# Ten of thirteen RMS norms per token instead of per matrix, with five unread matmuls in their waits

## The chip, the cores and the metric

The kernel runs on one core of a Trainium2 chip. The metric is the time of one execution on the device in microseconds, the median of three runs. TensorE is called PE in the rows (PEld is its loading of weights), VectorE DVE, ScalarE ACT, GpSimdE POOL.

## The reference

Two blocks one after the other on 256 tokens of width 1024, all in float32. The first has five feed-forward stages, a state-space mixer and a pooling mixer, with modulated RMS norms ahead of each; the second has two layers of a gated recurrence beside sparse attention, with a norm ahead of the projections and one behind the output product. What the change touches is the norm:

```
def rmsnorm(x, g):
    xf = x.astype(jnp.float32)
    y = xf * lax.rsqrt(jnp.mean(xf * xf, axis=-1, keepdims=True) + EPS)
    return (y * g.astype(jnp.float32)).astype(x.dtype)

def modulate(x, g, shift, scale):
    return rmsnorm(x, g) * (1 + scale) + shift
```

## The kernel before

Activations lie with the width on the partitions: `x` is 128 x 8 x 256, eight blocks of 128 features by 256 tokens. Weights stream from HBM in chunks of 1 MB through three slots of `raw` on SyncE's queue. ScalarE rounds each chunk to `w_hi` (L1288) and VectorE forms the rest, `w_lo` (L1721, `lo_at`). A product is then three one-pass matmuls, high by high, high by low and low by high (L630 to L632, or L683, L685, L688 where the blocks arrive one by one). The order of all work on every engine is written out by hand, with semaphores between engines.

A norm goes through the engines in this order. ScalarE squares the eight blocks of `x` into `scratch` (`squares`, L1301). TensorE's `norm` multiplies each by a 128 x 128 matrix of ones (L643), all eight into one bank, which leaves each token's sum in all 128 partitions. ScalarE's `root` takes the square root of 128 x 256 sums (L1309), VectorE's `recip` the reciprocal of 128 x 256 roots (L1731). VectorE's `apply` then makes, block by block, `scratch = src * scale * rstd` (L1747); ScalarE adds the shift and rounds to `u_hi` (L1316), and VectorE forms `u_lo` (L1752). TensorE's `first_products` (L683, L685, L688) starts on block k as its high half is there and takes its low half after that; 8 blocks by 6 records make 48.

Thirteen norms follow each other: `ctx_f0`, `lat_f0`, `ctx_ssd`, `lat_ssd`, `lat_f1`, `l1_f0`, `l1_pool`, `l1_f1`, `final`, `pre0`, `post0`, `pre1`, `post1`. Behind `final` VectorE scales `x` itself (L2174), and `pre0` squares the result. Behind `post0` and `post1` it scales `y_out` (L2429) and adds it to `x` (L2434), which `pre1` squares or the last transposes take (L1276). The last addition to `x` of a feed-forward stage is L1860.

Two float32 forms that the change puts into the norms stand elsewhere in this kernel: L1179 sums columns with `scratch` as the stationary operand and one column of ones as the moving one, and L1186 spreads a column over 128 partitions by a matmul with the identity. A float32 matmul leaves two records in the profile, a product of rounded operands one.

Of the kernel before, what the change touches and what calls it, by code (L numbers as in the profile page):

```python
# [30 lines left out]
ALU = mybir.AluOpType  # L31
ACT = mybir.ActivationFunctionType
AX = mybir.AxisListType

P = 128
T = 256
TT = T // P
D = 1024
KB = D // P
# [4 lines left out]
EPS = 1e-6  # L44
# [49 lines left out]
N = {name: i for i, name in enumerate(NORMS)}  # L94
SPLIT_NORMS = [n for n in NORMS if n not in ("final", "post0", "post1")]
NSP = {name: i for i, name in enumerate(SPLIT_NORMS)}
SCALED = [n for n in NORMS if n != "final"]
NSC = {name: i for i, name in enumerate(SCALED)}

# [73 lines left out]
def two_block_kernel(nc, a, out):  # L173

    ctx = ExitStack()
    with ctx:
# [15 lines left out]
        x = fixed("x", [P, KB, T])  # L192
# [4 lines left out]
        scratch = fixed("scratch", [P, KB, T])  # L197
        NCONST = P + 2 * T + P + 32 + 2 * T + 32 + ROT
        consts = fixed("consts", [P, NCONST])
        ones = fixed("ones", [P, P])  # L200
# [40 lines left out]
        rms = [over(f"rms{i}", [P, T], (60 + i) * KIB) for i in range(2)]  # L241
        rstd = [over(f"rstd{i}", [P, T], (62 + i) * KIB) for i in range(2)]
# [69 lines left out]
        y_out = over("y_out", [P, KB, T], 72 * KIB)  # L312
        x_out = over("x_out", [P, TT, D], 24 * KIB)

        ident = consts[:, 0:P]
# [11 lines left out]
        def col(name):  # L327

            tile, at, n = ROWS[name]
            return cols[:, tile * P + at:tile * P + at + n]  # L330

        bank = [ctx.enter_context(nc.psum_tensor(f"bank{i}", [P, 512], F32)) for i in range(8)]
# [4 lines left out]
        def make(*names):  # L337
            for name in names:
# [6 lines left out]
        make("hi_done", "chunk_used",  # L345
             "ada_half", "ada_done", "ada_rows", "ada_acc", "ada_turned", "mods_done", "silu_c",
             "cols_turned", "cols_done", "x_turned", "x_done",
             "squares", "stat_done", "root_done", "recip_done", "scaled", "u_hi_done", "u_done",
             "silu_done", "mult_done", "h_hi_done", "h_done", "y_done",
             "dve_step", "act_step")  # L350
        make("dt_taken", "dt_exp", "dt_cols", "tok_turned", "tok_done", "q_stored", 
# [12 lines left out]
        S = sem  # L364
# [262 lines left out]
        def _(pe):  # L627
# [10 lines left out]
            def norm(name, bk=3):  # L638

                n = N[name]  # L640
                for k in range(KB):
                    pe.wait_ge(S["squares"], KB * n + k + 1)
                    m = pe.matmul(bank[bk][:, 0:T], ones[:, :], scratch[:, k, :], start=k == 0, stop=k == KB - 1)  # L643
                m.then_inc(S["stat_done"], 1)

            def ada_sums(slots, loads, bk, by_half):

                for slot in slots:
                    pe.wait_ge(ada_in[slot], 16 * loads)
                for k in range(KB):  # L650
                    for blk in range(4):
                        strip = 32 * blk
                        at = 512 * (k % 4) + P * blk
                        w = (ada[slots[k // 4]][:, :, :].rearrange("p k n -> p (k n)")[:, at:at + P] if by_half else
                             ada[slots[blk // 2]][:, k, (blk % 2) * P:(blk % 2 + 1) * P])
                        m = pe.matmul(bank[bk][strip:strip + 32, 0:P], scv[:, k, :], w,  # L656
                                      start=k == 0, stop=k == KB - 1)
                    if k == KB // 2 - 1:
                        m.then_inc(S["ada_half"], 1)
                m.then_inc(S["ada_done"], 1)  # L660
# [144 lines left out]
            for t in range(ROW_TILES):  # L805
                n = P if t < ROW_TILES - 1 else LAST_ROWS
# [3 lines left out]
            for stream in range(2):  # L810
                for pr in range(KB // 2):
                    if stream:
                        pe.wait_ge(S["x_done"], pr + 1)
                    for kk in range(2):
                        for tile in range(TT):
                            k = 2 * pr + kk
                            m = pe.transpose(bank[4 + pr][:, kk * T + tile * P:kk * T + (tile + 1) * P],
                                             x_in[stream][:, tile, k * P:(k + 1) * P], ident)
# [14 lines left out]
            ffn(1, lambda: norm("ctx_ssd"))  # L833


            norm("lat_ssd")
            c0 = G["ssd_in"]
            take(c0)
            wh, wl = chunk(c0, KB, P)
            for k in range(KB):  # L840
                pe.wait_ge(S["u_done"], 8 * NSP["lat_ssd"] + k + 1)
                m = mm3(bank[2][:, :].rearrange("p (s t) -> p s t", s=2), wh[:, k, :], wl[:, k, :], both_hi[:, :, k, :],
                        both_lo[:, :, k, :], k == 0, k == KB - 1)
# [49 lines left out]
            for i in range(12):  # L893
# [3 lines left out]
                if i == 3:  # L897
# [3 lines left out]
                    for which, slab in enumerate((q_rows, dtt[0], dtt[5], dtt[6])):  # L901
                        for tile in range(TT):
                            at = (which * TT + tile) * 64
                            m = pe.transpose(bank[3][:, at:at + 64], slab[64:P, tile * P:(tile + 1) * P],
                                             ident[64:P, 64:P])
# [40 lines left out]
            for gd in range(2 * GROUPS):  # L946
# [8 lines left out]
                for h in range(EH):  # L955
                    if h % (EH // 2) == 0:
                        pe.wait_ge(S["m_done"], 2 * gd + h // (EH // 2) + 1)
                    for key, m_, parts in ((d, e_long[d], (0, 1)), (1 - d, e_short[d], (1 - d,))):
                        for lt in parts:
                            lhs = m_[:, h, lt * P:(lt + 1) * P] if m_ is e_long[d] else m_[:, h, :]  # L960
                            m = pe.matmul(bank[DIAG_BANKS[g % 2][lt]][:, h * HP:(h + 1) * HP], lhs,
                                          xl_tok[:, key, (g * EH + h) * HP:(g * EH + h + 1) * HP],
                                          start=d == 0 and h == 0 and m_ is e_long[d], stop=d == 1,
                                          skip_group_check=True)
# [3 lines left out]
            for u in range(INNER // P // 2):  # L968
# [7 lines left out]
                for kk in range(2):  # L976
                    for tile in range(TT):
                        k = 2 * u + kk
                        m = pe.transpose(bank[G_BANKS[u % 4]][:, kk * T + tile * P:kk * T + (tile + 1) * P],
                                         y[:, tile, k * P:(k + 1) * P], ident)  # L980
# [18 lines left out]
                        pe.wait_ge(S["x_done"], XD["ffn1"] + 2)  # L999
                    out_chunk(G["ssd_out"] + 2 * o + kh, o, kh, 5 + o % 3, g_hi, g_lo)  # L1000

            norm("lat_f1")
            ffn(2)
            norm("l1_f0")
            ffn(3)


            norm("l1_pool")
            c = G["pool"]
            take(c)  # L1010
            wh, wl = chunk(c, KB, 256)
# [8 lines left out]
                    m.then_inc(S["pool_first"], 1)  # L1020
            m.then_inc(S["chunk_used"], 1)
            pe.wait_ge(S["pool_in"], 16)
            pe.wait_ge(S["root_done"], N["l1_pool"] + 1)
            for g in range(len(WINDOWS)):
                pe.wait_ge(S["pool_kept"], g + 1)
                for db in range(2):
# [1 line left out]
                        m = pe.matmul(bank[g][:, db * T:(db + 1) * T], pq[:, tile, g, db * P:(db + 1) * P],  # L1028
                                      pool_m[:, 2 * g + tile, :], start=tile == 0, stop=tile == TT - 1)
                m.then_inc(S["pool_done"], 1)  # L1030
            norm("l1_f1", 4)
            ffn(4)
            norm("final")


            def level(l, i):
# [104 lines left out]

            pe.wait_ge(S["w2_in"], 64)
            for l in range(DEPTH):
                norm(f"pre{l}")
                g = G[f"proj{l}"]
                kept = NP_ * l
                for i, (_c, n, tok) in enumerate(PROJ):
                    if i >= 3:
                        pe.wait_ge(S["proj_kept"], kept + i - 2)
                    if tok:  # L1150
                        m = project_tokens(g + i, 4 + i % 3, n, u_hi, u_lo)
# [21 lines left out]
                    if i == AV_AT + 1:  # L1173
# [3 lines left out]
                        for un in range(H2 * TT):  # L1177
                            h, tile = un // TT, un % TT
# [82 lines left out]
                for o in range(4):  # L1261
                    for kh in range(2):
# [4 lines left out]
                        if o == 3 and kh == 0:  # L1267
                            pe.wait_ge(S["squares"], 8 * N[f"post{l}"] + 2)
                        out_chunk(G[f"out{l}"] + 2 * o + kh, o, kh, o % 3, fin_hi, fin_lo)
                norm(f"post{l}")  # L1270

            pe.wait_ge(S["x_done"], XD["out1"])
            for tile in range(TT):
# [8 lines left out]
        def _(act):  # L1282
# [23 lines left out]
            def root(name, bk=3):  # L1306
                n = N[name]
                act.wait_ge(S["stat_done"], n + 1)
                nc.scalar.activation(rms[n % 2][:, :], bank[bk][:, 0:T], ACT.Sqrt, bias=EPS, scale=1.0 / D)\  # L1309
                    .then_inc(S["root_done"], 1)  # L1310

            def rounded(name, dst, shift):
# [218 lines left out]
                nc.scalar.activation(pq[:, :, g, :], bank[4 + g][:, :].rearrange("p (t n) -> p t n", t=TT), ACT.Copy)\  # L1531
                    .then_inc(S["pool_kept"], 1)
            squares("l1_f1", x, after("pool"))
            root("l1_f1", 4)
            rounded("l1_f1", u_hi, shifted(1, 2, 0))
            ffn(4)
            squares("final", x, after("ffn4"))
# [171 lines left out]
        def _(ve):  # L1709
# [18 lines left out]
            def recip(name):  # L1728
                n = N[name]
                ve.wait_ge(S["root_done"], n + 1)  # L1730
                ve.reciprocal(rstd[n % 2][:, :], rms[n % 2][:, :]).then_inc(S["recip_done"], 1)  # L1731

            def modulation(l, s, v):

# [6 lines left out]

            def apply(name, src, scale, shift, dst_hi, dst_lo):

                ve.wait_ge(S["recip_done"], N[name] + 1)
                for k in range(KB + 1):
                    if k < KB:
                        ve.scalar_tensor_tensor(scratch[:, k, :], src[:, k, :], scale[:, k:k + 1],  # L1747
                                                rstd[N[name] % 2][:, :], ALU.mult, ALU.mult).then_inc(S["scaled"], 1)
                    if k:
                        b = k - 1  # L1750
                        ve.wait_ge(S["u_hi_done"], 8 * NSP[name] + k)
                        ve.scalar_tensor_tensor(dst_lo[:, b, :], scratch[:, b, :], shift(b),  # L1752
                                                dst_hi[:, b, :].bitcast(F32), ALU.add, ALU.subtract)\
                            .then_inc(S["u_done"], 1)
# [272 lines left out]
            n = 0  # L2027
# [141 lines left out]
            apply("l1_f1", x, mod_a, shifted(1, 2, 0), u_hi, u_lo)  # L2169
            ffn(4)  # L2170
            recip("final")
            ve.wait_ge(S["recip_done"], N["final"] + 1)
            for k in range(KB):
                ve.scalar_tensor_tensor(x[:, k, :], x[:, k, :], col("final_g")[:, k:k + 1], rstd[N["final"] % 2][:, :],  # L2174
                                        ALU.mult, ALU.mult).then_inc(S["x_done"], 1)


# [61 lines left out]
            for l in range(DEPTH):  # L2239
# [183 lines left out]
                    lo_at(c0 + i + 3)  # L2423
                recip(f"post{l}")
                n = N[f"post{l}"]
                ve.wait_ge(S["recip_done"], n + 1)
                for k in range(KB + 1):
                    if k < KB:
                        ve.scalar_tensor_tensor(scratch[:, k, :], y_out[:, k, :],  # L2429
                                                col("post")[:, 8 * l + k:8 * l + k + 1], rstd[n % 2][:, :],  # L2430
                                                ALU.mult, ALU.mult).then_inc(S["scaled"], 1)
                    if k:
                        ve.wait_ge(S["scaled"], 8 * NSC[f"post{l}"] + k)
                        ve.tensor_tensor(x[:, k - 1, :], x[:, k - 1, :], scratch[:, k - 1, :], ALU.add)\  # L2434
                            .then_inc(S["x_done"], 1)
# [27 lines left out]
```

## Time and profile before

| what | value |
|---|---|
| median of three runs | 2298.45 us (2296.09 to 2300.96) |
| the profiled execution | 2299.87 us |
| its span, first to last instruction | 2298.2 us |
| PE, PEld busy | 2137.4 us, 2017.5 us |
| DVE, ACT, POOL busy | 1469.2 us, 989.6 us, 174.3 us |
| mean granted TensorE clock | 0.941 |

The span is one execution as the hardware profiler saw it. Busy time is the union of an engine's instructions. The granted clock is the share of 2.4 GHz that TensorE had in a stretch, 1.00 or 0.50 (1.2 GHz); over a longer stretch it is their mean.

### The profile page before, as it was taken

How to read it: one execution, taken by the hardware profiler on the slowest of the kernel's cores; microseconds unless marked ns; L12 is line 12 of the kernel's file. 1: busy time of each engine (PE TensorE's matmuls, PEld its weight loads, DVE VectorE, ACT ScalarE, POOL GpSimd, SP SyncE). 2: the span in 40 equal slices, each digit the busy share in tenths (PEclk: the TensorE clock that was granted, in tenths of full speed). 3: DMA queues.
4: the chain of work that ended last, by engine and by line, in shares of the span. 5: the costliest groups of instructions: out<-in, count | busy, mean ns of one | idle time of the engine just before them, and what ended most of it. 6: DMA issues, size and time to landing. Idle time of an engine off the chain costs nothing.

```text
span 2298.2 us, 38375 instructions
## 1 busy us (share of the span) xinstructions
PE 2137.4 (93%) x16231; PEld 2017.5 (88%) x16231; DVE 1469.2 (64%) x1814; ACT 989.6 (43%) x1115; POOL 174.3 (8%) x153
## 2 busy tenths in 40 slices
PE   5999999989979899999999899899998989899887
PEld 4999999977749899999999899899997689899867
DVE  4547777788789957777545644547765444775543
ACT  3433455443325534334334433454445345444532
POOL 1000000000010000000000000003210000321000
PEclk9999999999988799999999999989998799899878
DMA  8678688733223357886655355535344044434401
GB/s 322 244 270 288 213 281 284 273 94 110 74 92 129 111 171 246 289 296 204 214 187 183 99 183 182 165 110 162 115 120 138 1 129 129 147 113 122 135 1 56
DMA packets 270792, 383.84 MB, mean 167 GB/s; under 512 B 8441, under 2 KB 230727, under 8 KB 270679
## 3 DMA queue, kind: packets, MB, share of 16 engines
q1 hardware_dynamic: 246983, 293.59, 39.5%
q0 software_dynamic: 22288, 85.02, 10.3%
q10 hardware_dynamic: 1408, 3.59, 0.4%
q8 instruction: 88, 1.44, 0.3%
q14 instruction: 25, 0.20, 0.0%
HBM read 381.06 MB, written 1.11 MB: 166 GB/s over the span
## 4 chain that ended last, share of the span: by engine, by line
PE 80%; DVE 13%; ACT 4%; issue 2%; DMA 0%; SPq 0%; DVEq 0%; ACTq 0%
PE bank L630 21%; PE bank L631 21%; PE bank L632 21%; PE bank L1057 3%; DVE w_hl L1721 2%; PE bank L643 2%; ACT w_hl L1288 1%; DVE e_long L2060 1%; DVE rstd L1731 1%; DVE e_long L2078 1%; PE bank L671 1%; DVE conv_acc L2009 1%; PE bank L1104 1%; PE bank L656 1%; PE bank L683 1%
## 5 line engine op out<-in xcount | busy, mean ns | idle before, releaser
L1721 DVE TENSOR_TENSOR w_hl<-raw,w_hl 128x2048 fp32r<-128x2048 f32 (+1 forms) x281 | 641.1, 2283 | 438.6 <-ACT w_hl L1288 438.3
L1288 ACT ACTIVATE w_hl<-raw 128x2048 fp32r<-128x2048 f32 (+1 forms) x281 | 531.9, 1893 | 220.8 <-PE bank L632 216.6
L630 PE MATMUL bank<-u_hl,w_hl 128*128 128x256 f32 x2080 | 596.5, 287 | 0.0
L631 PE MATMUL bank<-u_hl,w_hl 128*128 128x256 f32 x2080 | 592.6, 285 | 0.0
L632 PE MATMUL bank<-u_hl,w_hl 128*128 128x256 f32 x2080 | 592.2, 285 | 0.0
L630 PEld LDWEIGHTS bank<-u_hl,w_hl 128*128 128x128 f32 x2080 | 403.3, 194 | 10.1 <-issue 8.4
L631 PEld LDWEIGHTS bank<-u_hl,w_hl 128*128 128x128 f32 x2080 | 403.2, 194 | 0.0
L632 PEld LDWEIGHTS bank<-u_hl,w_hl 128*128 128x128 f32 x2080 | 403.1, 194 | 0.0
L630 PE MATMUL bank<-h_hi,w_hl 128*128 128x256 f32 x800 | 226.0, 282 | 2.3 <-DVE h_lo L1810 2.3
L631 PE MATMUL bank<-h_lo,w_hl 128*128 128x256 f32 x800 | 225.4, 282 | 0.0
L632 PE MATMUL bank<-h_hi,w_hl 128*128 128x256 f32 x800 | 225.2, 281 | 0.0
L630 PEld LDWEIGHTS bank<-h_hi,w_hl 128*128 128x128 f32 x800 | 150.8, 188 | 3.7 <-DVE h_lo L1810 2.5
L631 PEld LDWEIGHTS bank<-h_lo,w_hl 128*128 128x128 f32 x800 | 150.8, 189 | 0.0
L632 PEld LDWEIGHTS bank<-h_hi,w_hl 128*128 128x128 f32 x800 | 150.6, 188 | 0.0
L1786 DVE SCALAR_TENSOR_TENSOR ada_acc<-ada,silu_c,ada_acc 128x512 f32<-128x512 f32 x182 | 136.7, 751 | 5.8
L1336 ACT ACTIVATE h_hi<-h_full 128x512 fp32r<-128x512 f32 x50 | 31.6, 632 | 236.7 <-DVE h_full L1808 236.7
L630 PE MATMUL bank<-uc_hl,w_hl 128*128 128x256 f32 x336 | 97.2, 289 | 5.3 <-DVE w_hl L1721 5.3
L519 POOL DMA_DIRECT2D ada<-in_ada_w x64 | 48.0, 750 | 710.7 <-DVE ada_acc L1786 465.3
L1808 DVE TENSOR_TENSOR h_full<-h_silu,bank 128x512 f32<-128x512 f32 x55 | 37.8, 687 | 92.9 <-PE bank L632 92.9
L632 PE MATMUL bank<-uc_hl,w_hl 128*128 128x256 f32 x336 | 96.2, 286 | 0.0
L631 PE MATMUL bank<-uc_hl,w_hl 128*128 128x256 f32 x336 | 96.2, 286 | 0.0
L630 PE MATMUL bank<-w_hl,u_hl 128*128 128x256 f32 (+1 forms) x240 | 71.9, 300 | 16.5 <-DVE w_hl L1721 11.7
(373 smaller groups left out, 4106.7 us busy)
## 6 DMA issues: line engine op xcount, KB each, us to landing
ada<-in_ada_w POOLq DMA_DIRECT2D x72, 1024.0 KB, 6.9
raw<-in_w_in SPq DMA_DIRECT2D x60, 1024.0 KB, 5.2
raw<-in_ffn_w_gate SPq DMA_DIRECT2D x55, 1024.0 KB, 7.2
raw<-in_ffn_w_up SPq DMA_DIRECT2D x55, 1024.0 KB, 5.4
raw<-in_ffn_w_down SPq DMA_DIRECT2D x55, 1024.0 KB, 5.0
raw<-in_ssd_w_in SPq DMA_DIRECT2D x20, 1024.0 KB, 5.3
raw<-in_w_out SPq DMA_DIRECT2D x16, 1024.0 KB, 5.2
raw<-in_ssd_w_out SPq DMA_DIRECT2D x8, 1024.0 KB, 5.1
```

Source lines behind the costliest of these rows:

```text
L519: pool.dma_start(ada[half][:, :, :].rearrange("p k n -> p (k n)").rearrange("p (k n) -> p k n", n=512), src).then_inc(ada_in[half], 16)
L630: pe.matmul(out_, wh, xh, start=start, stop=False, skip_group_check=True)
L631: pe.matmul(out_, wh, xl, start=False, stop=False, skip_group_check=True)
L632: return pe.matmul(out_, wl, xh, start=False, stop=stop, skip_group_check=True)
L643: m = pe.matmul(bank[bk][:, 0:T], ones[:, :], scratch[:, k, :], start=k == 0, stop=k == KB - 1)
L656: m = pe.matmul(bank[bk][strip:strip + 32, 0:P], scv[:, k, :], w, start=k == 0, stop=k == KB - 1)
L1057: m = pe.matmul(bank[un // 4][:, (un % 4) * P:(un % 4 + 1) * P], ka[:, h, t], qa[:, h, t], start=True, stop=True)
L1288: nc.scalar.activation(whi[slot][:, 0:n], raw[slot][:, 0:n], ACT.Copy).then_inc(S["hi_done"], 1)
L1336: nc.scalar.activation(to[:, :, :].rearrange("p k t -> p (k t)"), hf[:, :], ACT.Copy)\
L1721: ve.tensor_tensor(wlo[slot][:, 0:n], raw[slot][:, 0:n], whi[slot][:, 0:n].bitcast(F32), ALU.subtract)\
L1786: m = ve.scalar_tensor_tensor(ada_acc[:, :], w, scv[:, k, 0:1], ada_acc[:, :], ALU.mult, ALU.add)
L1808: ve.tensor_tensor(hf[:, :], hs[:, :], bank[1][:, :], ALU.mult).then_inc(S["mult_done"], 1)
```

## The change

Ten norms (all but the first three) are made per token. TensorE's `norm_by_token` takes the squares as the stationary operand and one column of ones as the moving one, so that the sums of 256 tokens are two columns of 128 partitions. Root and reciprocal work on those two columns. A second step of TensorE spreads the reciprocals over the partitions, into columns 256 to 511 of the same bank, and VectorE's scaling reads them there, as its first operand, with `src` as the last. `keep_warm` multiplies the identity by 256 columns of constants into a bank that nobody reads: twice between the sums and the wait for the reciprocals, three times behind the spreading. A wait for a root ahead of the pooling matmuls is dropped.

```
+BY_TOKEN = {"lat_ssd": 3, "lat_f1": 3, "l1_f0": 3, "l1_pool": 3, "l1_f1": 4, "final": 3, "pre0": 2, "post0": 3,
+            "pre1": 2, "post1": 3}
+            def keep_warm(name, count):
+                b = bank[3 if BY_TOKEN[name] == 2 else 2]
+                for i in range(count):
+                    pe.matmul(b[:, 0:T], ident, consts[:, P:P + T], start=True, stop=True)
+
+            def norm_by_token(name):
+                n, b = N[name], bank[BY_TOKEN[name]]
+                for k in range(KB):
+                    pe.wait_ge(S["squares"], KB * n + k + 1)
+                    for tile in range(TT):
+                        m = pe.matmul(b[:, tile:tile + 1], scratch[:, k, tile * P:(tile + 1) * P], ones[:, 0:1],
+                                      start=k == 0 and tile == 0, stop=k == KB - 1, skip_group_check=True)
+                m.then_inc(S["stat_done"], 1)
+                keep_warm(name, 2)
+                pe.wait_ge(S["recip_done"], n + 1)
+                for tile in range(TT):
+                    m = pe.matmul(b[:, T + tile * P:T + (tile + 1) * P],
+                                  rstd[n % 2][:, tile:tile + 1].to_broadcast([P, P]), ident, start=True, stop=True)
+                m.then_inc(S["rstd_spread"], 1)
+                keep_warm(name, 3)
...
-            norm("lat_ssd")
+            norm_by_token("lat_ssd")
...
-            pe.wait_ge(S["root_done"], N["l1_pool"] + 1)
...
-                nc.scalar.activation(rms[n % 2][:, :], bank[bk][:, 0:T], ACT.Sqrt, bias=EPS, scale=1.0 / D)\
+                c = slice(0, TT if name in BY_TOKEN else T)
+                nc.scalar.activation(rms[n % 2][:, c], bank[BY_TOKEN.get(name, bk)][:, c], ACT.Sqrt, bias=EPS, scale=1.0 / D)\
...
-                ve.reciprocal(rstd[n % 2][:, :], rms[n % 2][:, :]).then_inc(S["recip_done"], 1)
+                c = slice(0, TT if name in BY_TOKEN else T)
+                ve.reciprocal(rstd[n % 2][:, c], rms[n % 2][:, c]).then_inc(S["recip_done"], 1)
+            def spread(name):
+                if name not in BY_TOKEN:
+                    ve.wait_ge(S["recip_done"], N[name] + 1)
+                    return rstd[N[name] % 2][:, :]
+                ve.wait_ge(S["rstd_spread"], NBT[name] + 1)
+                return bank[BY_TOKEN[name]][:, T:2 * T]
...
-                        ve.scalar_tensor_tensor(scratch[:, k, :], src[:, k, :], scale[:, k:k + 1],
-                                                rstd[N[name] % 2][:, :], ALU.mult, ALU.mult).then_inc(S["scaled"], 1)
+                        ve.scalar_tensor_tensor(scratch[:, k, :], r, scale[:, k:k + 1], src[:, k, :],
+                                                ALU.mult, ALU.mult).then_inc(S["scaled"], 1)
```

The other nine norms' lines change as `lat_ssd`'s does, and the scalings behind `final`, `post0` and `post1` as the one in `apply`.

## Rows read from the trace of the kernel before

**Rows 1.** the page, TensorE's busy time, and its granted clock in 40 slices of the span

```profile
PE 2137.4 (93%) x16231; PEld 2017.5 (88%) x16231; DVE 1469.2 (64%) x1814; ACT 989.6 (43%) x1115; POOL 174.3 (8%) x153
...
PEclk9999999999988799999999999989998799899878
```

**Rows 2.** groups of a norm by line: count, duration ns min/median/max, starts, forms

```profile
L643 PE MATMUL bank<-scratch,ones x208: 377/379/794, 24.1 to 2280.9; 128*128 128x256 f32 x104
...
L1309 ACT ACTIVATE rms<-bank x13: 383/383/384, 27.7 to 2281.3; 128x256 f32<-128x256 f32 x13
...
L1731 DVE RECIPROCAL rstd<-rms x13: 1753/1753/1754, 28.2 to 2281.7; 128x256 f32<-128x256 f32 x13
```

**Rows 3.** timeline of `final` and `pre0`: start us, us, engine, line, operation, count, idle before

```profile
1481.46 3.23 DVE L1860 SCALAR_TENSOR_TENSOR x<-bank,gate,x 128x256 f32<-128x256 f32 x8
...
1482.54 3.63 PE L643 MATMUL bank<-scratch,ones 128*128 128x256 f32 x16
1486.21 0.38 ACT L1309 ACTIVATE rms<-bank 128x256 f32<-128x256 f32 x1 [1.07 <-PE bank L643]
...
1486.63 1.75 DVE L1731 RECIPROCAL rstd<-rms 128x256 f32<-128x256 f32 x1 [1.94 <-ACT rms L1309]
1488.42 3.26 DVE L2174 SCALAR_TENSOR_TENSOR x<-x,cols,rstd 128x256 f32<-128x256 f32 x8
...
1494.17 6.47 PE L643 MATMUL bank<-scratch,ones 128*128 128x256 f32 x16 [8.00 <-ACT scratch L1301]
...
1502.96 0.88 DVE L1747 SCALAR_TENSOR_TENSOR scratch<-x,cols,rstd 128x256 f32<-128x256 f32 x2
...
1504.13 0.55 PE L683 MATMUL bank<-u_hl,w_hl 128*128 128x256 f32 x1 [3.48 <-ACT u_hl L1316]
...
1505.61 0.48 DVE L1752 SCALAR_TENSOR_TENSOR u_hl<-scratch,zero_col,u_hl 128x256 fp32r<-128x256 f32 x1
...
1506.40 0.48 DVE L1752 SCALAR_TENSOR_TENSOR u_hl<-scratch,zero_col,u_hl 128x256 fp32r<-128x256 f32 x1
```

**Rows 4.** timeline, TensorE: the first products behind `lat_f1`, `l1_f1`, `pre0`

```profile
859.43 0.55 PE L683 MATMUL bank<-u_hl,w_hl 128*128 128x256 f32 x1 [3.48 <-ACT u_hl L1316]
...
867.43 0.40 PE L688 MATMUL bank<-u_hl,w_hl 128*128 128x256 f32 x2
...
1291.62 0.55 PE L683 MATMUL bank<-u_hl,w_hl 128*128 128x256 f32 x1 [3.48 <-ACT u_hl L1316]
...
1298.71 0.40 PE L688 MATMUL bank<-u_hl,w_hl 128*128 128x256 f32 x2
...
1512.31 0.40 PE L688 MATMUL bank<-u_hl,w_hl 128*128 128x256 f32 x2
```

**Rows 5.** windows behind `lat_f1` and `l1_f1`: stretch, length, busy (count) by engine, clock, DMA

```profile
858.20:864.90 6.70, 5.46 (x25) 5.50 (x26) 6.30 (x17) 4.14 (x9) 0.00 (x0) 0.50 0.83 337
1291.60:1295.00 3.40, 3.38 (x16) 3.40 (x17) 3.40 (x9) 2.00 (x5) 0.00 (x0) 0.50 0.02 5
```

**Rows 6.** L1179's one-column matmuls on the timeline, then two windows at low clock

```profile
1726.13 4.66 PE L1179 MATMUL bank<-ones,scratch 128*128 128x1 f32 x32
...
2127.82 3.68 PE L1179 MATMUL bank<-ones,scratch 128*128 128x1 f32 x32
...
1728.60:1730.70 2.10, 2.10 (x11) 2.10 (x10) 0.50 0.00 0
...
2131.30:2134.60 3.30, 3.30 (x17) 3.30 (x17) 1.60 (x2) 1.89 (x3) 0.00 (x0) 0.50 0.15 16
```

**Rows 7.** L643 in a window at low clock; L1186, L1599 and L2224 by line or timeline

```profile
1496.00:1499.80 3.80, 3.80 (x10) 3.03 (x9) 0.50 0.00 0
...
1738.55 3.73 PE L1186 MATMUL bank<-consts,small 128*128 128x128 f32 x32
...
L1599 ACT ACTIVATE small<-bank x2: 183/184/184, 1730.8 to 2131.7; 128x16 f32<-128x16 f32 x2
...
L2224 DVE RECIPROCAL soft_sums<-soft_sums x1: 203/203/203, 1492.4 to 1492.4; 128x8 f32<-128x8 f32 x1
```

More of the change, by code:

```diff
@@ L96 @@
 NSP = {name: i for i, name in enumerate(SPLIT_NORMS)}
+BY_TOKEN = {"lat_ssd": 3, "lat_f1": 3, "l1_f0": 3, "l1_pool": 3, "l1_f1": 4, "final": 3, "pre0": 2, "post0": 3,
+            "pre1": 2, "post1": 3}
+NBT = {name: i for i, name in enumerate(BY_TOKEN)}
 SCALED = [n for n in NORMS if n != "final"]
@@ L347, in two_block_kernel @@
              "cols_turned", "cols_done", "x_turned", "x_done",
-             "squares", "stat_done", "root_done", "recip_done", "scaled", "u_hi_done", "u_done",
+             "squares", "stat_done", "root_done", "recip_done", "rstd_spread", "scaled", "u_hi_done", "u_done",
              "silu_done", "mult_done", "h_hi_done", "h_done", "y_done",
@@ L1000, in _ @@
                     out_chunk(G["ssd_out"] + 2 * o + kh, o, kh, 5 + o % 3, g_hi, g_lo)
-            norm("lat_f1")
+            norm_by_token("lat_f1")
             ffn(2)
-            norm("l1_f0")
+            norm_by_token("l1_f0")
             ffn(3)
-            norm("l1_pool")
+            norm_by_token("l1_pool")
             c = G["pool"]
@@ L1030, in _ @@
                 m.then_inc(S["pool_done"], 1)
-            norm("l1_f1", 4)
+            norm_by_token("l1_f1")
             ffn(4)
-            norm("final")
+            norm_by_token("final")
             def level(l, i):
@@ L1143, in _ @@
             for l in range(DEPTH):
-                norm(f"pre{l}")
+                norm_by_token(f"pre{l}")
                 g = G[f"proj{l}"]
@@ L1269, in _ @@
                         out_chunk(G[f"out{l}"] + 2 * o + kh, o, kh, o % 3, fin_hi, fin_lo)
-                norm(f"post{l}")
+                norm_by_token(f"post{l}")
             pe.wait_ge(S["x_done"], XD["out1"])
@@ L1533, in _ @@
             squares("l1_f1", x, after("pool"))
-            root("l1_f1", 4)
+            root("l1_f1")
             rounded("l1_f1", u_hi, shifted(1, 2, 0))
@@ L1742, in apply @@
             def apply(name, src, scale, shift, dst_hi, dst_lo):
-                ve.wait_ge(S["recip_done"], N[name] + 1)
+                r = spread(name)
                 for k in range(KB + 1):
                     if k < KB:
-                        ve.scalar_tensor_tensor(scratch[:, k, :], src[:, k, :], scale[:, k:k + 1],
-                                                rstd[N[name] % 2][:, :], ALU.mult, ALU.mult).then_inc(S["scaled"], 1)
+                        ve.scalar_tensor_tensor(scratch[:, k, :], r, scale[:, k:k + 1], src[:, k, :],
+                                                ALU.mult, ALU.mult).then_inc(S["scaled"], 1)
                     if k:
@@ L2171, in _ @@
             recip("final")
-            ve.wait_ge(S["recip_done"], N["final"] + 1)
+            r = spread("final")
             for k in range(KB):
-                ve.scalar_tensor_tensor(x[:, k, :], x[:, k, :], col("final_g")[:, k:k + 1], rstd[N["final"] % 2][:, :],
+                ve.scalar_tensor_tensor(x[:, k, :], r, col("final_g")[:, k:k + 1], x[:, k, :],
                                         ALU.mult, ALU.mult).then_inc(S["x_done"], 1)
@@ L2425, in _ @@
                 n = N[f"post{l}"]
-                ve.wait_ge(S["recip_done"], n + 1)
+                r = spread(f"post{l}")
                 for k in range(KB + 1):
                     if k < KB:
-                        ve.scalar_tensor_tensor(scratch[:, k, :], y_out[:, k, :],
-                                                col("post")[:, 8 * l + k:8 * l + k + 1], rstd[n % 2][:, :],
-                                                ALU.mult, ALU.mult).then_inc(S["scaled"], 1)
+                        ve.scalar_tensor_tensor(scratch[:, k, :], r, col("post")[:, 8 * l + k:8 * l + k + 1],
+                                                y_out[:, k, :], ALU.mult, ALU.mult).then_inc(S["scaled"], 1)
                     if k:
```

## The prediction

> **What bounds the kernel now.** I read the page first: TensorE holds 93% of the span, and the granted clock dips in places [rows 1]. The dips matter more than the busy share, so I next looked where they are. The norms: thirteen reciprocals of 1.75 us stand in the trace, ten of them in norms that the change touches, and nothing else of size is in a norm but the column sums and a 0.38 us root [rows 2]. The timeline around two norms shows the chain [rows 3]: sums 1482.54 to 1486.17, root, reciprocal, first scaling at 1488.42, so 2.25 us from the sums' end (call that moment E) to the first scaling. In a norm followed by matmuls the first product starts 1.17 us after the first scaling (1502.96 to 1504.13), so TensorE idles 3.4 us. The reader should see that VectorE, ScalarE and TensorE wait for each other there and nothing hides it: norms are on the path that sets the end.
>
> Then the product stage behind a norm (48 records of L683, L685 and L688), from its first product to its end: 859.43 to 867.83, 8.4 us; 1291.62 to 1299.11, 7.5 us; 1504.13 to 1512.71, 8.6 us [rows 3, 4]. All five such stages take 8.4, 8.5, 7.5, 8.6 and 7.5 us, mean 8.1. Why so long? VectorE hands over one block of eight per 0.79 us (its third low half starts at 1505.61, its fourth at 1506.40) [rows 3]. The eighth would start at 1506.40 + 4 x 0.79 = 1509.56 and be ready 7.1 us after the first scaling at 1502.96; with the last two records of TensorE the stage would end at 7.5 us. It ends at 1.17 + 8.1 = 9.3. The other 1.8 us are the clock: behind each of the ten norms it fell to 0.50 (1.2 GHz), for stretches of about 3.4 or 6.8 us, one of each shown [rows 5]. Before each fall TensorE had finished its sums and stood idle for 2 to 4 us.
>
> **The change, part by part.** All prices are per norm, against E of before; "full" is 2.4 GHz, "low" 1.2 GHz.
>
> *Column sums.* Sixteen records of 256 columns (3.63 us) become 32 records of one column, because now the squares are the stationary side. The trace has that form at L1179, 32 records twice: 3.68 us and 4.66 us [rows 6]. At full clock that is no change (+0.05). The second figure is dearer because the clock fell under it: 11 records in 2.10 us at 0.50, 0.21 each, against 0.11. In the other run the clock is 0.50 right behind it (2131.30 to 2134.60). So in both runs of 32 one-column records the clock went down during them or at their end, though PE counts as busy throughout. Bounds: +0.05 and +1.0, or 6.8 us when all are low; I take +0.45, about half way.
>
> *Root and reciprocal.* On two columns, not 256. Nearest rows: the root of 16 columns, 0.18 us, and a reciprocal of 8, 0.20 us [rows 7]. With three hand-overs of 0.04 to 0.05 the result is there at E + 0.5; the bounds, no cost at all and the 0.25 us reciprocal of 16, move this by 0.2 and it matters little, as the next term covers it.
>
> *Two unread matmuls.* Four records of 256 columns, (3.63 - 0.38) / 15 = 0.217 each full, 0.42 low (10 records, one of them cut, in 3.80 us) [rows 7]. They start 0.14 before E, as the last one-column record is some 0.25 long, and end at E + 0.73 full or E + 1.55 low. They are therefore the later of the two: the spreading waits 0.2 or 1.0 us for matmuls that nobody reads.
>
> *Spreading.* Two matmuls, four records of 128 columns: L1186 has the form, 32 in 3.73 us, 0.11 each [rows 7]; low 0.21, by the one-column rows [rows 6]. With the last one's tail, 0.6 full, 1.0 low. First scaling at E + 1.4 full, E + 2.6 low, against E + 2.25 now: 0.85 us earlier or 0.35 later.
>
> *Scaling from a bank.* VectorE reads the spread factor from a bank. Eight scalings with a bank operand took 3.23 us (L1860) and eight without 3.26 (L2174) [rows 3]: no cost. Bounds: nothing to 0.02 us each, 1.6 us over the 80.
>
> *Three unread matmuls.* Six records, 1.3 us full: TensorE is free at E + 2.5, and the first block is ready at E + 1.4 + 1.17 = 2.6, so they are hidden. Low, they run to E + 4.9 while the first block is ready at 3.8, and now lies at 3.4: products start 1.5 us later than before.
>
> *Waits.* In TensorE's queue everything behind the norm already waited for the scaled blocks, so the new wait for the reciprocal holds up nothing else. No DMA is added or moved. The removed wait for the root ahead of the pooling matmuls had long been met. Some 30 more records per norm change no queue that is on the path.
>
> *Products.* Where the clock is back before they start, they keep up with VectorE: end at E + 2.3 + 7.5 = 9.8. Where low lasts to about E + 6, products from E + 4.9 with four or five low records, the rest 0.12 each, end near 11.3. Middle 10.5; with the dearer sums 10.9. Before: 2.25 + 9.3 = 11.5. I take 0.65 us gained.
>
> *Sum.* Seven norms with products behind (`lat_ssd`, `lat_f1`, `l1_f0`, `l1_pool`, `l1_f1`, `pre0`, `pre1`): 7 x 0.65 = 4.6 gained. In `final`, `post0` and `post1` only the first scaling counts: -0.8 full, +0.8 low with the sums, taken as +0.3: 3 x 0.3 = 0.9 lost. `pre0` has its sums at low clock already (6.47 us) [rows 3] and would take 6.8: 0.3 lost. Net 3.4 us gained against the profiled execution's 2299.87: 2296.5. That execution is 1.4 us over the median of 2298.45, which would put it at 2295.1; part of the 1.4 is probably how the low stretches fell in it, and I take 2296.0 between the two.
>
> The trace shows the fall behind ten idle waits of before; the Trainium skill, "TensorE: Matmul & The Clock Gate", section "What's actually happening", says "the default state is throttled, and activity releases the throttle". By that rule alone matmuls put into the waits would hold the clock, the first rival below; the one-column rows are why I don't follow it all the way.
>
> **The rivals.**
>
> *The clock stays up (0.12).* If the unread matmuls and the sums count as work, first scaling comes at E + 1.4 and the stage ends at E + 8.9, 2.6 us earlier: 7 x 2.6 + 3 x 0.8 = 20.6 gained, 2279. For it: idle time inside a norm shrinks to nearly nothing. Against: both one-column runs [rows 6].
>
> *It stays up in about half of the norms (0.13).* 2287 or so. Where in a norm the clock falls varies from norm to norm in before, so some may be spared.
>
> *The clock falls early in the sums and comes back late: slower (0.15).* Sums +1.0, scaling +0.35, products start at E + 5.9 and are still low: the stage ends at 1.0 + 11.3 = 12.3, +0.8, seven times, and 1.35 for each of the other three: 9.7 us lost, 2309.5. It decides from the point where the low stretch outlasts the five unread matmuls, which at low clock are 4.2 us that the path must wait through. For it: the 4.66 us row. Against: these same matmuls are dense work, and in before the clock came back under the dense products.
>
> *Nothing (0.10).* The stage's gain is taken back by the weight splits behind it (VectorE owes them 2.3 us each right after the scaling), 2298.5. Against: the products of before run into the next chunk without a gap.
>
> *As forecast (0.50).* 2296.0, its own range 2291 to 2300.
>
> **Numbers.** 0.2% is 4.6 us, about what a measurement of this kernel can tell from no change: faster means below 2293.9, slower above 2303.1. Of the likeliest case 0.13 lies below, 0.35 within, 0.02 above; with the first two rivals 0.38 faster, with "nothing" and a piece of the slow case 0.46 the same, 0.16 slower. The range takes in the half-held case and most of the way to the slow one: 2286 to 2303. The 20.6 us case and the full slow case are left out.
>
> **What would show it.** In the changed profile: ten reciprocals near 0.2 us and three of 1.75; the sums as 32 one-column records of 3.7 to 4.7 us; low-clock stretches that begin during the sums or at E and end before or just after the first product, while VectorE paces the products at 0.79 per block; the scalings still 0.48 each. If the mean granted clock rises clearly above 0.941 and products start 2.6 us after E, the first rival holds. If the first scaling comes later than E + 2.25 in most norms and the low stretch still lies on the products, the slow one. I am wrong if one-column records hold the clock, or if the unread matmuls at low clock cost more than the idle time that they replace.

## The result and the profile after

The changed kernel takes 2293.57 us (median of 20 runs, 2287.94 to 2302.97) against 2299.51 us before (median of 20 runs, 2295.64 to 2302.87). The ratio is 0.9975 with a 95% interval of 0.9968 to 0.9983: 5.8 us faster, by the interval 3.9 to 7.4. The forecast was 2296.0, some 2.4 us faster than the median it started from: the right way, with less than half of the gain. The changed kernel also varies more, over 15 us where the one before varies over 7.

The page of the changed kernel has the same shape as before, with a little more for PE to do and the clock dips moved. The first fence is from that page, the second from its list of cores (span and mean clock).

```profile
span 2293.0 us, 38975 instructions
...
PE 2163.9 (94%) x16531; PEld 2046.2 (89%) x16531; DVE 1452.4 (63%) x1814; ACT 987.3 (43%) x1115; POOL 174.4 (8%) x153
...
PEclk9999999999988799999999999999998799999878
```

```profile
core 0: 2293.0 us, clock 0.946
```

The groups of a norm, by line, answer to [rows 2]: count, duration min/median/max, starts, forms. Ten roots of 0.17 us and ten reciprocals of 0.17 us stand beside the three old ones of each. The scalings with a bank operand take 477 ns, the ones without 480: reading from the bank cost nothing.

```profile
L1335 ACT ACTIVATE rms<-bank x13: 172/172/384, 28.7 to 2275.8; 128x2 f32<-128x2 f32 x10, 128x256 f32<-128x256 f32 x3
```

```profile
L1758 DVE RECIPROCAL rstd<-rms x13: 165/166/1753, 29.1 to 2276.0; 128x2 f32<-128x2 f32 x10, 128x256 f32<-128x256 f32 x3
```

```profile
L1781 DVE SCALAR_TENSOR_TENSOR scratch<-bank,mod_scale,x x40: 475/477/486, 477.0 to 1287.7; 128x256 f32<-128x256 f32 x40
L1781 DVE SCALAR_TENSOR_TENSOR scratch<-rstd,mod_scale,x_ctx x16: 475/480/485, 45.1 to 280.6; 128x256 f32<-128x256 f32 x16
```

Two norms of this one execution show the two ways it goes. In `lat_f1` the clock never fell. TensorE's timeline there (start, duration, line, count): sums, two unread, spreading, three unread, first product at once behind them, and the last product of the stage.

```profile
850.73 3.63 PE L661 MATMUL bank<-ones,scratch 128*128 128x1 f32 x32
854.23 1.11 PE L653 MATMUL bank<-consts 128*128 128x256 f32 x4
855.17 0.61 PE L667 MATMUL bank<-consts,rstd 128*128 128x128 f32 x4
855.62 1.46 PE L653 MATMUL bank<-consts 128*128 128x256 f32 x6
856.99 0.36 PE L709 MATMUL bank<-u_hl,w_hl 128*128 128x256 f32 x1
...
862.96 0.40 PE L714 MATMUL bank<-u_hl,w_hl 128*128 128x256 f32 x2
```

```profile
850.70:854.40 3.70, 3.70 (x35) 3.70 (x34) 0.95 (x3) 0.81 (x2) 2.29 (x3) 1.00 1.01 302
854.40:857.00 2.60, 2.60 (x15) 2.11 (x14) 1.17 (x4) 0.83 (x3) 0.12 (x1) 1.00 1.00 390
857.00:864.00 7.00, 7.00 (x56) 6.93 (x56) 5.57 (x14) 5.07 (x8) 0.00 (x0) 1.00 0.74 297
```

The second fence gives the same stretch in three windows; the granted clock is the number before the last two, 1.00 in each. Spreading ends at E + 1.42 (E is the end of the sums, 854.36), the first product starts at E + 2.63, the stage ends at E + 9.0. The prediction's prices at full clock were 1.4, 2.6 and 8.9. In `l1_pool` the clock fell right behind the sums:

```profile
1255.06 3.65 PE L661 MATMUL bank<-ones,scratch 128*128 128x1 f32 x32
1258.57 1.87 PE L653 MATMUL bank<-consts 128*128 128x256 f32 x4
1260.23 1.06 PE L667 MATMUL bank<-consts,rstd 128*128 128x128 f32 x4
1261.08 2.01 PE L653 MATMUL bank<-consts 128*128 128x256 f32 x6
```

```profile
1258.90:1262.10 3.20, 3.20 (x11) 2.71 (x10) 0.94 (x3) 0.27 (x2) 0.00 (x0) 0.50 0.02 5
1262.30:1270.00 7.70, 6.99 (x52) 6.30 (x50) 6.11 (x15) 5.77 (x11) 0.00 (x0) 1.00 0.10 30
```

At 0.50 the two unread matmuls take 1.87 us instead of 1.11, and the spreading starts at E + 1.52, though the reciprocals were there at E + 0.48. But from 1262.3 the clock is back at full, before the products. That is how the change wins: a low stretch that lay on the products ([rows 5]) now lies on matmuls that nobody reads, as here and for the most part in `l1_f0`, or is not there at all, as in `lat_ssd`, `lat_f1` and `l1_f1`. `pre0` comes out of an idle stretch at low clock and stays there through its sums, 6.96 us, against 6.47 in [rows 3]:

```profile
1484.93 6.96 PE L661 MATMUL bank<-ones,scratch 128*128 128x1 f32 x32 [3.67 <-ACT scratch L1326]
```

From the start of the sums to the end of the 48 product records, before and after in the two profiled executions: `lat_f1` 15.5 and 12.6 us, `l1_f0` 15.7 and 13.8, `l1_pool` 16.6 and 15.0, `l1_f1` 14.7 and 12.6, `pre0` 18.5 and 18.3, `pre1` 16.4 and 16.8. Of the six, four gain 1.7 to 2.9 us; together they take 97.4 us before and 89.1 after. (The products of `lat_ssd` have another form.) For `lat_f1` before, the sums are this row, and the end is in [rows 4]:

```profile
852.34 3.62 PE L643 MATMUL bank<-scratch,ones 128*128 128x256 f32 x16
```

### The profile page after: what moved, and what is told of

The parts are those of the page before. It is cut to its first block, busy times and chain, and to the rows that moved or that the text cites. A ratio compares the mean times of both kernels' runs of the same rounds, so it can differ in the third digit from the quotient of the medians.

```text
span 2293.0 us, 38975 instructions
## 1 busy us (share of the span) xinstructions
PE 2163.9 (94%) x16531; PEld 2046.2 (89%) x16531; DVE 1452.4 (63%) x1814; ACT 987.3 (43%) x1115; POOL 174.4 (8%) x153
## 3 DMA queue, kind: packets, MB, share of 16 engines
HBM read 381.06 MB, written 1.11 MB: 167 GB/s over the span
## 4 chain that ended last, share of the span: by engine, by line
PE 80%; DVE 13%; ACT 4%; issue 3%; DMA 0%; SPq 0%; ACTq 0%; DVEq 0%
PE bank L633 21%; PE bank L634 21%; PE bank L635 21%; PE bank L1082 3%; DVE w_hl L1747 2%; PE bank L661 2%; ACT w_hl L1313 2%; DVE e_long L2094 1%; PE bank L653 1%; DVE e_long L2112 1%; PE bank L697 1%; DVE conv_acc L2043 1%; PE bank L1129 1%; PE bank L682 1%; DVE scratch L1781 1%
## 5 line engine op out<-in xcount | busy, mean ns | idle before, releaser
L633 PEld LDWEIGHTS bank<-u_hl,w_hl 128*128 128x128 f32 x2080 | 404.0, 194 | 10.1 <-issue 8.4
L1358 ACT ACTIVATE h_silu<-bank 128x512 f32<-128x512 f32 x55 | 32.9, 598 | 116.9 <-PE bank L635 113.0
```

What stands on the lines that cost most here:

```text
L633: pe.matmul(out_, wh, xh, start=start, stop=False, skip_group_check=True)
L1358: nc.scalar.activation(hs[:, :], bank[0][:, :], ACT.Silu).then_inc(S["silu_done"], 1)
```

## The experiments

Two theories stood against each other. A: the gain is the clock, which the products now have at full; the short root and reciprocal are mostly eaten by what is put beside them. B: the gain is the short root and reciprocal, and the unread matmuls do nothing. A second question was what makes the clock fall inside the new norm, and whether the two unread matmuls ahead of the spreading earn their time. Each run is given by its ratio to the kernel before, timed on the same chip in five rounds (medians before: 2299.6 us for the first four, 2299.31 us for the last four).

**No unread matmul.**

```
-                keep_warm(name, 2)
                 pe.wait_ge(S["recip_done"], n + 1)
...
-                keep_warm(name, 3)
```

> The change without its five unread matmuls per norm. Theory A (the gain comes from the clock that the unread matmuls bring back before the products; the shorter root and reciprocal alone are worth little): first scaling 1.0 to 1.4 us earlier in each norm at full clock, but the clock falls in all ten norms and lies on the products, so within 2 us of the kernel before. Theory B (the gain is the shorter root and reciprocal, ten times 1 us; the unread matmuls do nothing): 8 to 11 us faster than before, that is faster than the change.

Measured 0.9987 (0.9977 to 0.9996), 2295.9 us: 3.0 us faster than before, 0.9 to 5.3. That is far from B's 8 to 11 and a little more than A's 2. The prices of B's steps were right, though: the first scaling of `lat_f1` is at E + 1.28 instead of 2.31, and in the seven norms where the clock is low by then it is at E + 1.6 to 1.8. It is given back behind, as the windows over `lat_f1` show: the clock falls in all ten norms. The first row is the stretch from the sums to just behind the first scaling, with PE busy 0.71 of 1.60 us; the second holds the products, at 0.50.

```profile
854.90:856.50 1.60, 0.71 (x4) 0.52 (x4) 0.49 (x2) 0.17 (x1) 0.16 (x1) 1.00 1.01 385
856.70:863.30 6.60, 5.96 (x28) 5.99 (x29) 6.04 (x15) 4.66 (x9) 0.00 (x0) 0.50 0.90 366
```

There the stage from sums to the last product takes 14.7 us against 15.5 before, for 1.0 us won ahead of it.

**Only the two ahead of the spreading.**

```
                 m.then_inc(S["rstd_spread"], 1)
-                keep_warm(name, 3)
```

> The change with the two unread matmuls ahead of the spreading and without the three behind it. Theory A: the two delay the scaling by 0.2 us (full) to 1 us (low) and the clock still falls on the products, so 2 to 6 us slower than before. Theory B: as the change, some 6 us faster.

Measured 1.0005 (0.9995 to 1.0014), 2300.34 us: no gain is left. B's 6 us faster is excluded; A's 2 to 6 us slower is met at its edge only, as the interval runs from 1.2 us faster to 3.2 us slower. `l1_f1` of this run has the slow rival of the prediction whole: sums lengthened to 4.07 us by a fall under them, the two unread at low clock, spreading at E + 1.7, and one low stretch from there over the products.

```profile
1281.44 4.07 PE L661 MATMUL bank<-ones,scratch 128*128 128x1 f32 x32
1285.38 2.05 PE L653 MATMUL bank<-consts 128*128 128x256 f32 x4
1287.22 1.06 PE L667 MATMUL bank<-consts,rstd 128*128 128x128 f32 x4
```

```profile
1284.50:1294.60 10.10, 8.89 (x38) 8.27 (x38) 6.25 (x16) 3.99 (x9) 0.00 (x0) 0.50 0.01 2
```

**Only the three behind the spreading.**

```
                 m.then_inc(S["stat_done"], 1)
-                keep_warm(name, 2)
                 pe.wait_ge(S["recip_done"], n + 1)
```

> The change without the two unread matmuls ahead of the spreading, with the three behind it. The two are what the scaling waits for (0.3 us at full clock, 1.0 at low), so if they only delay, this is 1 to 5 us faster than the change, 6 to 11 us faster than before. If they help to bring the clock back, it is no faster than the change, about 4 to 6 us faster than before.

Measured 0.9950 (0.9936 to 0.9964), 2286.96 us: 11.5 us faster than before, twice the change's gain. So the two ahead of the spreading cost 5.8 us beside the three behind it, and 4.1 us without them (1.0005 against 0.9987 in the two runs above). The profiled executions show the delay: over the ten norms the first scaling comes at E + 1.66 on average, and at E + 2.18 with the two. They also show what the two gave. With them the clock stayed at full in three of the seven norms followed by products, without them it fell in all seven, in `lat_f1` under the sums:

```profile
851.99 4.11 PE L661 MATMUL bank<-ones,scratch 128*128 128x1 f32 x32
```

```profile
855.00:861.80 6.80, 6.27 (x24) 5.64 (x24) 3.88 (x11) 2.45 (x6) 0.78 (x1) 0.50 1.02 396
```

That stage takes 14.8 us, and 12.6 with the two. Over the six norms of above the sum is 90.2 us here and 89.1 with the two, and the 4.9 us between the two profiled spans are matched by a stretch of untouched code, told of below, that is 5.0 us shorter here. That the kernel is faster without the two is measured; that their delay is the reason is argued, not shown. `l1_f0` of this run: the clock is low from the sums' end, the spreading starts at E + 0.53 all the same, the three unread matmuls take the rest of the low stretch, and the products run at full.

```profile
1063.36 1.22 PE L666 MATMUL bank<-consts,rstd 128*128 128x128 f32 x4 [0.53 <-DVE rstd L1757]
1064.37 2.56 PE L653 MATMUL bank<-consts 128*128 128x256 f32 x6
```

```profile
1063.30:1066.50 3.20, 3.14 (x9) 2.70 (x10) 1.70 (x6) 0.91 (x2) 0.00 (x0) 0.50 0.01 4
1066.80:1072.60 5.80, 5.80 (x50) 5.80 (x49) 4.57 (x12) 4.41 (x7) 0.00 (x0) 1.00 0.01 3
```

**The old norm with unread matmuls in its wait.**

```
                 m.then_inc(S["stat_done"], 1)
+                if name in ("lat_ssd", "lat_f1", "l1_f0", "l1_pool", "l1_f1", "pre0", "pre1"):
+                    for i in range(7):
+                        pe.matmul(bank[2][:, 0:T], ident, consts[:, P:P + T], start=True, stop=True)
```

> The kernel before with one thing added: seven unread matmuls of 256 columns (3.0 us at full clock) right behind the column sums of the seven norms that are followed by products, in the idle 3.4 us that are there anyway. Root and reciprocal stay at 256 columns. Theory A: the clock stays at full through the products, each of which ends up to 1.8 us earlier, so 8 to 13 us faster than before. Theory B: no change, within 2 us.

Measured 0.9944 (0.9932 to 0.9957), 2286.95 us: 12.9 us faster than before, with the 0.38 us root and the 1.75 us reciprocal in place. So the clock alone is worth twice the whole change, which is A's main claim. The six norms take 86.6 us instead of 97.4, and that is most of the 12.4 us between the two profiled spans. Over `lat_f1` the seven matmuls fill the wait, and the clock reads 1.00 from the sums to the last product, which ends at E + 9.9 instead of E + 11.9.

```profile
853.72 3.62 PE L643 MATMUL bank<-scratch,ones 128*128 128x256 f32 x16
857.18 3.19 PE L647 MATMUL bank<-consts 128*128 128x256 f32 x14
860.82 0.36 PE L686 MATMUL bank<-u_hl,w_hl 128*128 128x256 f32 x1 [0.46 <-ACT u_hl L1319]
```

```profile
857.40:867.30 9.90, 9.44 (x64) 8.69 (x63) 8.36 (x17) 5.53 (x10) 0.11 (x1) 1.00 0.80 314
```

**The change with dense sums.**

```
-                    for tile in range(TT):
-                        m = pe.matmul(b[:, tile:tile + 1], scratch[:, k, tile * P:(tile + 1) * P], ones[:, 0:1],
-                                      start=k == 0 and tile == 0, stop=k == KB - 1, skip_group_check=True)
+                    m = pe.matmul(b[:, 0:T], ones[:, :], scratch[:, k, :], start=k == 0, stop=k == KB - 1)
```

> The change with the column sums in their old form (matrix of ones stationary, 256 columns of squares moving), with everything behind them as in the change, five unread matmuls included. The two columns that the root then takes are not the sums per token, so the norm's values are left wrong; only the time is read. Theory A with the one-column sums as what lets the clock fall: no low stretch in the norms that follow dense work, 15 to 20 us faster than before. If the one-column form does not matter: as the change, some 6 us faster.

Measured 0.9908 (0.9894 to 0.9921), 2278.1 us: 21.2 us faster than before. The root there takes two columns that are not the sums per token, so only the time of this kernel can be used. The sums take the same 3.62 us as the one-column ones; but for 0.1 us between E and the first scaling, nothing in the norms got shorter than in the change but what the clock made so. It does not fall in any of the seven norms followed by products; over `lat_f1`:

```profile
849.00:862.00 13.00, 13.00 (x86) 11.99 (x85) 7.69 (x20) 6.42 (x12) 2.42 (x3) 1.00 0.87 323
```

**Widened sums: the same sum 128 times.** That run pointed to a form that makes the sums per token and is dense as well: squares stationary as in the change, but all 128 columns of ones as the moving side.

```
-                        m = pe.matmul(b[:, tile:tile + 1], scratch[:, k, tile * P:(tile + 1) * P], ones[:, 0:1],
+                        m = pe.matmul(b[:, tile * P:(tile + 1) * P], scratch[:, k, tile * P:(tile + 1) * P], ones[:, :],
...
+                sums_at = (bank[BY_TOKEN[name]][:, 0:T].rearrange("p (t n) -> p t n", t=TT)[:, :, 0] if name in BY_TOKEN else
+                           bank[bk][:, c])
```

> The change with the moving side of the column sums widened from one column of ones to 128 (the same sum 128 times over; the root takes the first column of each token tile). Weight loads pace both forms, so at full clock the sums should still take 3.6 to 3.7 us. If it is the one-column form that lets the clock fall, no low stretch is left in the norms behind dense work and the time is that of the run with dense sums, 20 to 22 us faster than before, now with the right values. If the clock fell for the form of the stationary side or for the waits, it is as the change, some 6 us faster.

Measured 0.9923 (0.9908 to 0.9937), 2281.03 us: 17.7 us faster than before (14.5 to 21.2 by the interval, so the 20 to 22 expected was on the high side). The interval lies clear of the change's, so the width of the moving side, which is all that differs, makes some 12 us here. The sums take 3.74 us for 128 columns, 0.11 more than for one. The windows cover `lat_f1`, `l1_f0`, `l1_pool` and `l1_f1` from the sums to the last product, all at 1.00:

```profile
852.62 3.74 PE L661 MATMUL bank<-ones,scratch 128*128 128x128 f32 x32
```

```profile
852.60:865.30 12.70, 12.70 (x98) 12.12 (x97) 7.69 (x20) 6.13 (x12) 2.41 (x3) 1.00 0.90 331
1058.00:1070.70 12.70, 12.70 (x98) 12.13 (x97) 8.01 (x22) 6.98 (x15) 0.00 (x0) 1.00 0.25 83
1256.20:1270.00 13.80, 12.57 (x96) 11.66 (x94) 9.40 (x25) 9.02 (x19) 0.00 (x0) 1.00 0.28 93
1277.10:1289.80 12.70, 12.70 (x97) 12.08 (x97) 9.27 (x24) 6.79 (x14) 0.00 (x0) 1.00 0.01 1
```

The norms hold only part of the 12 us. In the profiled executions the six take 81.1 us instead of the change's 89.1, 8.0 less. Another 4.5 us lie in the attention between `pre0`'s products and `post0`'s sums, where no instruction differs. First the change, then this run:

```profile
1503.20:1869.50 366.30, 346.60 (x2538) 321.00 (x2537) 210.66 (x208) 164.37 (x207) 46.43 (x22) 0.93 0.39 119
```

```profile
1499.00:1860.80 361.80, 344.36 (x2537) 319.32 (x2536) 211.68 (x208) 164.91 (x208) 46.41 (x22) 0.93 0.39 120
```

It took 361.8 to 362.6 us in all four runs with dense or widened sums and 363.6 to 366.4 in the six others. Why it follows the form of the sums is not shown.

**Widened sums, no unread matmul.** Both `keep_warm` calls are dropped from the kernel with widened sums.

> The run with widened sums, without any unread matmul. If the short waits left (0.5 us and 1.2 us per norm) do not cost the clock, as fast as with them or 1 us faster (scaling 0.1 us earlier), 19 to 22 us faster than before. If they do, low stretches come back on the products of part of the norms: 8 to 17 us faster than before.

Measured 0.9925 (0.9911 to 0.9939), 2280.55 us: 17.2 us faster than before, the same as with them, between the two cases expected. With widened sums the waits of 0.5 and 1.2 us mostly no longer cost the clock. In the profiled execution it still fell on the products of `l1_pool` and of `l1_f1`, whose stage then ended at E + 9.9 instead of 8.9. Against that the scaling starts 0.07 us earlier in each norm. The two runs' medians differ by 0.5 us, and their order is not settled. So A had one thing too low: once the sums do not cost the clock, the short root and reciprocal leave waits that seldom cost it either, and no filler is needed. The six norms take 82.5 us here, against 86.6 with the old root and reciprocal and the clock held by fillers.

```profile
1280.90:1284.10 3.20, 3.20 (x17) 3.20 (x17) 3.20 (x9) 2.04 (x4) 0.00 (x0) 0.50 0.00 0
```

**Widened sums and the two long waits filled.**

```
-                keep_warm(name, 3)
+                keep_warm(name, 13 if name in ("final", "post1") else 3)
```

> The run with widened sums and ten more unread matmuls (4.3 us at full clock) behind the spreading of final and post1, where TensorE idles 4 to 5 us more before the sums of pre0 and before the last transposes. Expected: pre0's sums at full clock, 3.7 instead of 6.9 us, and the last sixteen transposes' records 1.8 us shorter: 4 to 5 us faster than the run with widened sums alone, about 25 us faster than before. A rival: clock stretches elsewhere (in the attention) decide, and nothing is seen.

Measured 0.9901 (0.9882 to 0.9920), 2273.3 us: 22.8 us faster than before, the fastest kernel of all, 5.1 us by the ratios and 7.7 us by the medians under the one without the extra matmuls on the same chip. The two figures differ because four of its six executions took 2270.5 to 2274.0 us and the other two 2280.3 and 2282.3. `pre0`'s sums take 3.81 us instead of 6.09, and the window from `final`'s sums to the end of `pre0`'s products has the clock at 1.00 throughout.

```profile
1475.98 5.78 PE L653 MATMUL bank<-consts 128*128 128x256 f32 x26
1481.90 3.81 PE L661 MATMUL bank<-ones,scratch 128*128 128x128 f32 x32 [0.15 <-ACT scratch L1326]
```

```profile
1471.00:1494.60 23.60, 23.45 (x165) 21.77 (x164) 14.01 (x42) 13.55 (x30) 1.80 (x1) 1.00 0.14 45
```

The last transposes' records took 1.97 us where the run with widened sums alone has 3.39. `pre0`'s 2.3 us in the sums and these 1.4 make 3.7 us; the rest is within what the intervals of the two runs allow, and a stretch of untouched code, told of below, differed by 4.4 us between their profiled executions.

## Why the prediction came out as it did

**Right: the mechanism and most prices at each clock level.** Bank reads cost nothing, root and reciprocal together 0.34 us, spreading ends at E + 1.4 at full clock, the unread matmuls hold the spreading up at low clock, three of them are hidden at full. At low clock the first scaling was put at E + 2.6 and came at 2.62 in `l1_pool` and 2.81 in `pre0` and `pre1`; the first product was put at E + 4.9 and came at 4.77 in `pre0` and 3.98 in `pre1`. In `final`, `post0` and `post1` the first scaling came at E + 2.33, 2.64 and 2.54 against 2.24 before, 0.8 us lost in sum where 0.9 was forecast.

**Mis-sized: the products term, 0.65 us gained per norm.** The six norms for which all 48 product records are there gained 2.9, 1.9, 1.7, 2.1, 0.2 and -0.4 us, mean 1.4. Two parts of the term were off. The sums were charged 0.45 us for a fall under them; in the profiled execution all sums but `pre0`'s and `pre1`'s took 3.63 to 3.65 us, as before (those two 6.96 and 6.48 us, against 6.47 and 5.52 before; in `pre1` the clock fell 2.5 us into them). And the stage's end was put at E + 10.5, the middle of 9.8 and 11.3; `lat_f1` and `l1_f1` ended at E + 9.0 with the clock never low, `l1_f0`, `pre1` and `pre0` at E + 10.1, 10.4 and 11.4, mean of the five 10.0. The 9.8 starts from a first scaling at E + 2.3, for which the prediction gives no row: its own prices were 1.4 and 2.6, and with 1.4 the end is the 8.9 that it kept for the first rival. This is the case "it stays up in about half of the norms", which got 0.13 as a rival though it is what much of the measured gain is made of: the clock did not fall in three of the seven norms with products. Its time of 2287 was not reached all the same. Seven times the missing 0.75 us is 5 us, while the forecast fell short by 2.4 us only: in the profiled execution part of the surplus was lost again further on. That the time came so near is luck to that extent.

One reading of before was also too narrow. Low stretches of 3.4 or 6.8 us follow eight of the ten norms; behind `final` it is 10.2 us, and behind `post1` the clock stays low to the end of the span, 13 us. The reading has no effect on the term for the products.

**The surplus was lost in untouched code.** From the end of `pre1`'s products to the sums of `post1` nothing was changed, and the stretch took 375.1 us before and 377.8 after. In the other runs it took between 372.8 (the old norm with unread matmuls) and 377.8. The mean clock in these windows is 0.91 or 0.92:

```profile
1894.30:2272.10 377.80, 350.37 (x2537) 324.59 (x2536) 211.09 (x222) 167.38 (x210) 46.57 (x22) 0.91 0.34 104
```

```profile
1892.40:2265.20 372.80, 347.02 (x2536) 321.95 (x2535) 211.11 (x222) 167.35 (x210) 46.58 (x22) 0.92 0.34 105
```

The three shortest (372.9, 372.9 and 373.4 us: three unread matmuls behind the spreading, the old norm with fillers, the two long waits filled) have 61.4 us of it at low clock, the seven others (375.0 to 377.9) 64.9. So the low stretches go with the difference between short and long, but not with that between 375 and 378. What decides where they fall is open, and with one profiled execution of each kernel it can't be told whether it is chance. Five microseconds of spread from one stretch of attention is as much as the effect looked for, and the span of one profiled execution can't be read against another to better than that.

**The step from the profiled execution to the median failed too.** 1.4 us was half taken off because three runs had a median of 2298.45; over twenty it is 2299.51, next to the profiled 2299.87. Without it the forecast would have been 2296.5 and the shortfall clearer.

**The rivals.** "The clock stays up" as a whole, 20.6 us by rows of before, is not what the change does; the run with dense sums is that case, and measured 21.2. Its six norms gained 2.7 us each (97.4 to 81.2 us), where this rival said 2.6. The reason given against it, the two one-column runs in [rows 6], was the right one: the run with widened sums differs from the change in the moving side alone, and it has the clock. The slow rival happened in single norms, not in sum. "Nothing" is out.

The trace bears on the sentence of the Trainium skill, "TensorE: Matmul & The Clock Gate", section "What's actually happening", quoted in the prediction, in both directions. Seven dense matmuls in an idle wait held the clock in every norm they were put in (in `pre0` and `pre1` it was low earlier, under the sums). After 32 one-column records, with PE busy the whole time, it was low in seven of the change's ten norms.

## What to carry to other kernels

Ahead of any shortening of a wait on TensorE's path, look at the granted clock behind it: here a wait of 3.4 us cost 1.1 to 2.2 us more on the products that followed, and seven fillers in each idle wait of the old norm (12.9 us) were worth more than a reciprocal ten times shorter with one-column sums (3.0 us). Ask of each filler what waits behind it: three behind the last thing that TensorE owed to others gained 7 to 9 us, two ahead of it cost 4 to 6 although they held the clock in some norms. If a matmul takes the same time with a wide moving side as with a narrow one, try the wide one: here the narrow one kept the engine busy in the profile, and its clock fell. With the wide one the fillers were no longer needed.

## What the hardware showed beyond that

A float32 matmul with a 128 x 128 stationary side takes the same time per record with one moving column as with 128: 3.63 us and 3.74 us for 32 records, about 0.11 us each. With one column the clock was low during such a run or within 1.1 us of its end in seven of the ten norms of the changed kernel (in `pre0` it was low when the sums began, in `pre1` it fell under them). With 128 columns and the same unread matmuls it fell in none of the seven norms followed by products; without the unread matmuls it fell in two of them, under the products. At low clock one record takes 0.21 us in either form.
